# First layer's expert input products with the weights stationary and the tokens streaming

## What was changed

In the first layer the 128x128 block of w1 (then of w3) is the stationary operand and the token strip streams: 128 columns for a single expert, 64 for each of a pair. For a pair the blocks of both experts are loaded in turn, each as a full 128x128 block. The result has hidden units on partitions and tokens on the free axis, which is the form that the output product wants, so the activation's transpose, its copy and their semaphores go. w1's product lies in one bank and w3's in another; silu waits for the first alone. The activation is written to two buffers in turn. The second layer is as before.

```diff
-        AB_PS = (PS[2], PS[6])
-        AT_PS = (PS[3][:, 0:P], PS[6][:, 2 * P:3 * P])
+        AB_PS = PS[6]
+        AT_PS = PS[6][:, 2 * P:3 * P]
+        ABT_PS = PS[2:4]
+        ACT_T = (ACTT, ACTV)
...
                     pe.wait_ge(L["xT_scalar"], u.n(1))
                     pe.wait_ge(L["xT_vector"], u.n(1))
+                    if not summed:
+                        for m in (0, 1):
+                            for (slot, _), r in zip(experts, rows):
+                                for k in range(KD):
+                                    mm = pe.matmul(ABT_PS[m][:, r], expert_w13(slot)[:, m, k, :], XGT[:, u.slot() % 2, k, r],
+                                                   start=k == 0, stop=k == KD - 1)
+                            mm.then_inc(L["ab_ps" if m else "a_ps"], 1)
+                        return
                     for k in range(KD):
                         for (slot, _), r in zip(experts, rows):
                             mm = pe.matmul(ab[r, 0:2 * HIDDEN].rearrange("p (m h) -> p m h", m=2),
...
-                        pe.wait_ge(L["actT"], u.n(1))
+                        pe.wait_ge(L["actT" if summed else "act"], u.n(1))
...
                     for (slot, _), r in zip(experts, rows):
-                        mm = pe.matmul(yp[h][r, :], ACTT[:, r], expert_w2(slot)[:, h * HALF:(h + 1) * HALF],
+                        rows_T = ACTT if summed else ACT_T[u.slot() % 2]
+                        mm = pe.matmul(yp[h][r, :], rows_T[:, r], expert_w2(slot)[:, h * HALF:(h + 1) * HALF],
                                        start=True, stop=True)
...
-                    act_T(u)
+                    if summed:
+                        act_T(u)
                     tokens_T(At(0, n + 1))
...
-                    act.wait_ge(L["ab_ps"], u.n(1))
-                    nc.scalar.activation(SIL[:, :], ab[:, 0:HIDDEN], ACT.Silu).then_inc(L["silu"], 1)
+                    act.wait_ge(L["ab_ps" if summed else "a_ps"], u.n(1))
+                    nc.scalar.activation(SIL[:, :], (ab if summed else ABT_PS[0])[:, 0:HIDDEN], ACT.Silu).then_inc(L["silu"], 1)
...
                     dve.wait_ge(L["silu"], u.n(1))
-                    tt(ACTV[:, :], SIL[:, :], ab[:, HIDDEN:2 * HIDDEN], ALU.mult).then_inc(L["act"], 1)
+                    if summed:
+                        tt(ACTV[:, :], SIL[:, :], ab[:, HIDDEN:2 * HIDDEN], ALU.mult).then_inc(L["act"], 1)
+                    else:
+                        dve.wait_ge(L["ab_ps"], u.n(1))
+                        tt(ACT_T[u.slot() % 2][:, :], SIL[:, :], ABT_PS[1][:, 0:P], ALU.mult).then_inc(L["act"], 1)
```

More of the change, by code:

```diff
@@ L634, in hybrid_backbone @@
             "x_in0", "x_in1", "x_in2", "x_in3", "indices_copied",
-            "xT_ps", "xT_scalar", "xT_vector", "ab_ps", "silu", "act", "actT_ps", "actT", "y_ps", "y_scalar",
-            "y_vector")} for l in range(DEPTH)]
+            "xT_ps", "xT_scalar", "xT_vector", "ab_ps", "silu", "act", *(("a_ps",) if l < DEPTH - 1 else ("actT_ps", "actT")),
+            "y_ps", "y_scalar", "y_vector")} for l in range(DEPTH)]
         h_dram, y_dram, mod_dram = scratch
@@ L1306, in _ @@
                 L = loop[l]
-                ab, at, yp, ring_n, every = AB_PS[l], AT_PS[l], Y_PS[l], RING_X, len(SEQUENCE[l])
+                ab, at, yp, ring_n, every = AB_PS, AT_PS, Y_PS[l], RING_X, len(SEQUENCE[l])
                 summed = l == DEPTH - 1
@@ L1636, in _ @@
                 L = loop[l]
-                ab, at, yp, every = AB_PS[l], AT_PS[l], Y_PS[l], len(SEQUENCE[l])
+                ab, at, yp, every = AB_PS, AT_PS, Y_PS[l], len(SEQUENCE[l])
                 summed = l == DEPTH - 1
@@ L1670, in _ @@
                     silu(At(0, n))
-                    act_T(At(0, n))
+                    if summed:
+                        act_T(At(0, n))
                     tokens_T(At(0, n + 1))
@@ L1679, in _ @@
                             silu(At(i, c))
-                            act_T(At(i, c))
+                            if summed:
+                                act_T(At(i, c))
                             tokens_T(At(i, c + 1))
```

## The program it belongs to

```python
N_EXPERTS, TOP_K, EXPERT_HIDDEN = 64, 8, 128

def moe_ffn(h, rw, rb, w1, w3, w2, sw1, sw3, sw2):
    ...
    a = jnp.einsum('td,edh->teh', h, w1)
    b = jnp.einsum('td,edh->teh', h, w3)
    act = (jax.nn.silu(a) * b * gate[..., None].astype(h.dtype))
    routed = jnp.einsum('teh,ehd->td', act, w2)
    shared = (jax.nn.silu(h @ sw1) * (h @ sw3)) @ sw2
    return (routed + shared).astype(h.dtype)
```

## Where the time went without the edit

| what | value |
|---|---|
| median of 3 runs (lowest to highest) | 1443.16 us (1442.6 to 1449.97) |
| the profiled execution | 1440.99 us |
| its span | 1438.9 us |
| mean granted clock of TensorE | 0.951 of full speed |
| TensorE (PE) busy | 1286.8 us, 89% |
| weight loads (PEld) busy | 703.7 us, 49% |
| VectorE busy | 544.0 us, 38% |
| ScalarE busy | 292.7 us, 20% |
| read and written in HBM | 368.77 MB and 30.47 MB |

### One profiled run, no edit

How to read it: one execution, slowest core, us unless ns; L and a number is a source line. 1 busy time by engine, 2 the same in 40 slices (tenths; PEclk the granted TensorE clock), 3 DMA queues, 4 the chain that set the end, 5 groups by cost and what they waited for, 6 DMA issues and landing times.

```text
span 1438.9 us, 19065 instructions
## 1 busy us (share of the span) xinstructions
PE 1286.8 (89%) x6357; PEld 703.7 (49%) x6357; DVE 544.0 (38%) x1327; ACT 292.7 (20%) x715; POOL 301.0 (21%) x394
## 2 busy tenths in 40 slices
PE   5999995999978999989898969899987699999994
PEld 1443452444444566656565634466544354545451
DVE  5303632446575322213232216646456521211124
ACT  0100112333211222212222211202621111111110
POOL 1001002344204133333332300100620411110000
PEclk9899997999988999999999989999998799999997
DMA  9875308545326899999999569341421999999960
GB/s 337 318 269 195 150 0 252 192 172 196 123 105 228 314 377 380 362 372 377 374 380 389 200 241 402 97 165 45 118 103 73 386 401 385 406 408 399 405 252 30
DMA packets 113083, 373.30 MB, mean 259 GB/s; under 512 B 17978, under 2 KB 24380, under 8 KB 104792
## 3 DMA queue, kind: packets, MB, share of 16 engines
q1 hardware_dynamic: 89112, 313.50, 57.9%
q0 software_dynamic: 23008, 55.40, 10.5%
q10 hardware_dynamic: 864, 3.15, 0.5%
HBM read 368.77 MB, written 30.47 MB: 277 GB/s over the span
## 4 chain that ended last, share of the span: by engine, by line
PE 41%; SPq 13%; DMA 6%; DVE 3%; issue 3%; ACT 1%; POOL 0%; POOLq 0%; DVEq 0%; ACTq 0%
PE bank L1331 11%; SPq L646 10%; PE bank L1353 6%; PE bank L1363 5%; PE bank L1319 3%; PE bank L939 3%; DMA qkv<-in_exp_w 2%; PE bank L1141 2%; PE bank L947 2%; DMA probs_T<-in_exp_w 1%; PE bank L1032 1%; PE bank L1022 1%; SPq L774 1%; PE bank L1184 1%; SPq L765 1%
## 5 line engine op out<-in xcount | busy, mean ns | idle before, releaser
L1331 PE MATMUL bank<-weights,b_qk 128*64 128x256 f32 (+2 forms) x1040 | 160.6, 385 | 1.9 <-DVE b_qk L2291 1.5
L1331 PEld LDWEIGHTS bank<-weights,b_qk 128*64 128x64 f32 (+2 forms) x1040 | 110.6, 147 | 62.2 <-issue 34.3
L2297 DVE TENSOR_TENSOR expert_act<-silu_a,bank 128x128 f32<-128x128 f32 x76 | 21.9, 288 | 309.6 <-ACT silu_a L1654 309.6
L1363 PE MATMUL bank<-tokens_h,a_k 128*128 128x512 f32 x208 | 103.1, 619 | 0.0
L1353 PE MATMUL bank<-weights,expert_act_T 128*64 128x512 f32 (+2 forms) x260 | 92.4, 625 | 9.3 <-DMA weights<-in_exp_w 4.7
L2528 POOL DMA_INDIRECT shift_scale_gate_norm<-scratch_h,gather_index x82 | 84.9, 1035 | 70.6 <-POOL gather_index L2525 68.4
L1331 PE MATMUL bank<-features_h,b_qk 128*32 128x256 f32 (+2 forms) x512 | 95.2, 382 | 0.4
L1319 PE MATMUL bank<-tab,shift_scale_gate_norm 128*128 128x128 f32 x624 | 83.0, 276 | 8.5 <-DMA shift_scale_gate_norm<-scratch_h,gather_index 8.5
L2481 POOL TENSOR_SCALAR probs<-probs,prob_recip 128x512 f32<-128x512 f32 (+1 forms) x36 | 48.4, 1352 | 177.2 <-DVE prob_recip L2022 177.1
L1654 ACT ACTIVATE silu_a<-bank 128x128 f32<-128x128 f32 x76 | 21.1, 277 | 314.3 <-PE bank L1331 314.3
L1141 PE MATMUL bank<-weights,features_h 128*128 128x512 f32 x192 | 84.3, 593 | 0.8 <-ACT features_h L1441 0.8
(11 more groups left out here) (360 smaller groups left out, 1961.1 us busy)
## 6 DMA issues: line engine op xcount, KB each, us to landing
weights<-in_exp_w SPq DMA_DIRECT2D x195, 512.0 KB, 12.3
features_h<-in_exp_w SPq DMA_DIRECT2D x64, 512.0 KB, 11.0
qkv<-in_exp_w SPq DMA_DIRECT2D x64, 512.0 KB, 15.9
shift_scale_gate_norm<-in_ada_w SPq DMA_DIRECT2D x24, 1024.0 KB, 8.3
a_q<-in_exp_w SPq DMA_DIRECT2D x32, 512.0 KB, 13.4
weights<-in_w_in SPq DMA_DIRECT2D x6, 2048.0 KB
shift_scale_gate_norm<-scratch_mod POOLq DMA_DIRECT2D x16, 512.0 KB, 8.7
c_padded<-in_ada_w SPq DMA_DIRECT2D x8, 1024.0 KB, 6.1
```

The source lines that it names most:

```text
L1331: mm = pe.matmul(ab[r, 0:2 * HIDDEN].rearrange("p (m h) -> p m h", m=2), XGT[:, u.slot() % 2, k, r], expert_w13(slot)[:, :, k, :], start=k ...
L1363: mm = pe.matmul(ACC[g][h][:, :], GROW[:, u.slot() % 2, g * P:(g + 1) * P], YSB[:, u.slot() % 2, h * HALF:(h + 1) * HALF], start=False, st ...
```

## Expected

TensorE and the DMA engines both set the first layer's expert loop's pace, TensorE slightly more. Pairs +48 us and transposes 8 us back make +40 us of work; 5 us less idle leaves +35 us: 1478 us, range 1455 to 1515.

## On the chip

Change in run time: +1.7%.

The change made the kernel slower: 1467.08 us, median of 4 runs (1466.02 to 1470.14), against 1442.88 us, median of 4 (1440.0 to 1449.97), for the kernel before. The ratio is 1.0167, 95% interval 1.0141 to 1.0193, or about +24 us.

The account below looks back on a forecast made before the run.

Parts of the forecast that it names:

- the price of an instruction from the token transposes: First layer's input products: each full 128x128 weight load costs 0.107 us, as a token transpose does, and sets the pace.
- +48 us for 15 pairs: First layer's expert loop: a pair's 64 loads take 6.9 us, 3.2 more than before, over 15 pairs.
- no change for a single's products: First layer's single-expert units: 32 loads at 0.107 us plus the tail take 3.6 us, against 3.7 before.
- 0.16 us back in every unit: First layer's expert loop: dropping the activation's transpose frees 0.16 us of TensorE per unit, 8 us over 50 units.
- what TensorE's waits give back: First layer's expert loop: weights come earlier than a slower TensorE needs them, so 5 of its 16 idle us vanish.
- The strongest case for a faster kernel: Pairs' input products: loads behind streams cost half, pairs stay at 3.7 us, time about 1435 us; faster by over 0.5%: 0.06.

## Review

### Why the prediction was right, and which term was off

**The main cause.** In the changed kernel a pair of experts takes 64 full 128x128 weight loads at 0.112 us each, 7.17 us, where the two strips of 64 tokens ran side by side in the array's two halves in 3.61 us before. With the pairs' old products put back and the singles left new, the kernel took 1445.92 us, against 1467.08 us with the whole change and 1443 us before. With the pairs' loads half as wide and everything else kept (half of their hidden units left out), a pair's products took 3.85 us and the kernel 1444.86 us.

**What sets the pace.** The forecast took the price of an instruction from the token transposes (0.107 us), held that the loads and not the streamed columns set it, and got 6.9 us for a pair and +48 us for 15 pairs. The step held: the products measured 7.17 us. They had taken 3.61 before, so they grew by 3.56 us and not by 3.2: a load cost 0.112 us and not 0.107, and the old products were a little shorter than the 3.7 us taken. With the transpose gone a pair's unit grew by 3.41 us, 51 us for 15. That the strips ran side by side before shows where the two experts' weights lie in buffers of different names (kernel before, start us, us, what, count):

```profile
583.62 0.38 PE L1331 MATMUL bank<-features_h,b_qk 128*64 128x256 f32 x1
583.66 0.38 PE L1331 MATMUL bank<-qkv,b_qk 128*64 128x256 f32 x1
583.84 0.38 PE L1331 MATMUL bank<-features_h,b_qk 128*64 128x256 f32 x1
```

Two instructions, one of each expert, start 0.04 us apart, and the next two 0.22 us after them. In the Trainium skill, page "TensorE: Matmul & The Clock Gate", section "What picks the tile position", an output's start partition picks the columns of the array that a product uses. The trace agrees: 32 instructions of 256 streamed columns, whose outputs start at partitions 0 and 64 in turn, took 3.61 us for a pair, and 16 of them 3.53 us for a single.

**Singles and the transpose.** The forecast was no change for a single's products and 0.16 us back in every unit. A single's products rose by about 0.12 us, from 3.53 to 3.64, which took most of the 0.16 back: its unit fell from 6.49 to 6.43 us behind another single and rose from 6.75 to 6.82 behind a pair. Over 35 units 1.7 us came back, where about 6 had been expected, and 0.9 of it in the loop's first unit. TensorE's work grew by 51.1 - 1.7 = 49.4 us, not 40.

**The term that was mis-sized: what TensorE's waits give back.** The prediction saw 16 us of idle time and a clock of 0.97 in the loop. It let only 5 us of the idle time vanish, a figure with no row behind it, and had no term for the clock. What came back was 23.4 us. Taking 22 MB of w2 loads away from the kernel before, with its products untouched, shortened its loop from 355.9 to 332.5 us, so 23.4 us of it were due to late weights. Of these, 14.3 us are the waits themselves (five: 4.4, 3.9, 3.7, 1.3 and 1.0 us). The other 9 us come after the three long ones, as the timeline of the kernel before shows (start us, us, what, count, wait):

```profile
769.06 1.09 PE L1353 MATMUL bank<-qkv,expert_act_T 128*64 128x512 f32 x1 [3.94 <-DMA probs_T<-in_exp_w]
...
770.96 5.89 PE L1331 MATMUL bank<-a_q,b_qk 128*128 128x256 f32 x16
...
779.89 3.69 PE L1331 MATMUL bank<-weights,b_qk 128*128 128x256 f32 x16
```

After a wait of 3.94 us the same kind of product took 5.89 us, and 3.69 us nine microseconds later. Behind the waits of 4.4 and 3.7 us it went the same way. Set against the same units in the kernel with fewer bytes, the waits of 4.4, 3.9 and 3.7 us cost 2.8, 3.2 and 3.0 us beyond their own length. Behind the short waits nothing of the kind shows:

```profile
677.20 0.61 PE L1353 MATMUL bank<-qkv,expert_act_T 128*64 128x512 f32 x1 [1.28 <-DMA probs_T<-in_exp_w]
...
678.20 3.72 PE L1331 MATMUL bank<-a_q,b_qk 128*128 128x256 f32 x16
```

The granted clock says why. Stretches around a short and a long wait, with the clock as third from the right (the columns are us, busy time of PE, PEld, DVE, ACT, POOL, clock, DMA share, GB/s):

```profile
675.00:685.00 10.00, 8.62 (x44) 5.36 (x42) 3.52 (x10) 2.62 (x6) 2.75 (x6) 1.00 1.00 391
762.00:778.00 16.00, 12.06 (x47) 7.15 (x44) 2.54 (x9) 2.03 (x5) 2.87 (x5) 0.79 1.01 385
```

From 762 to 778 us it was 0.79 of full speed, so part of that stretch ran at 1.2 GHz and part at 2.4; from 675 to 685 us it stayed at 2.4. The changed kernel needs weights later, never waits for them and holds a clock of 1.00 through the loop. Its loop took 381.9 us with all bytes and 381.9 us with 22 MB fewer. So 49.4 us of work less 23.4 us of waits and slow clock gives the measured +26.0 us of loop, and with it the +24 us of time. The forecast of +35 us had +40 less 5. The direction and the range held by the mechanism, but that the size came so near was in part luck: two errors of opposite sign, 9 us too little work and 18 us too little given back, left it 9 us too high for the loop and 11 for the time.

**The other side.** The strongest case for a faster kernel was a load that costs half as much behind a stream. It does not: 0.112 us a load in pairs, 0.114 in singles.

### What to carry to other kernels

Before swapping the operands of a small product, count the weight loads and multiply them by what one load costs. Streaming hides behind a load only up to the load's own length: with one full load each, 64 and 128 streamed columns took 0.11 us and 256 took 0.22. Strips that ran side by side in parts of the array lose that when each weight block fills it. Where an engine and the transfers are both nearly full, price the engine's new work against the loop with its waits taken out, clock included, and not against the loop's measured length: here the first gives +49 us and the second +26 us. The same holds for a gain. With the pairs' loads half as wide, a pair's unit took 6.80 us instead of 10.06, which is 49 us less work for 15 of them, but the time fell by only 22 us, as 16.6 us of waits for weights came back and with them the slower clock (0.91 of full speed from 720 to 800 us).

### What the runs showed that was not expected

- Full 128x128 loads and 128-column streams overlap almost fully. 32 instructions, each with such a load, took 3.64 us, 0.114 us each. The load alone accounts for about 0.11 us, as 64 loads with half the stream show (0.112 us each). The stream alone would be about 0.11 us too, an estimate from 256 columns, which took 3.53 / 16 = 0.221 us.
- Waits of some length cost more than their length. The three waits of 3.7 to 4.4 us were each followed by about 3 us lost at the lower clock, and the two of 1.0 and 1.3 us by less than 0.1 us. Together 14.3 us of waits made the loop 23.4 us longer.
- Taking 22 MB of some 125 MB out of the loop's transfers made the kernel before faster by 21 us and left the changed one's loop at 381.9 us.
